# Weight splits in four parts, loads ordered by the release of their buffers, and q, k, v, u groups evicted by one engine

### What does this kernel compute?

```python
def trunk_layer(x, cond, P, l, ctx):
    mod = (jax.nn.silu(cond) @ P['w_mod'][l] + P['b_mod'][l])[:, None, :]
    sh1, sc1, g1, sh2, sc2, g2 = jnp.split(mod, 6, axis=-1)
    h = rmsnorm(x, P['norm1_g'][l]) * (1 + sc1) + sh1
    aq, ak, av, bu, bv, cq, ck, cv, gl = jnp.split(h @ P['w_in'][l], SPLIT_IDX, axis=-1)
    ...
    ob = chunk_gmlp(bu, bv, P['b_v_norm'][l], P['b_ws'][l], P['b_bs'][l])
    ...
    gates = jax.nn.sigmoid(gl.astype(jnp.float32)).astype(x.dtype).reshape(b, s, N_BRANCH, D_MODEL)
    merged = (gates[:, :, 0] * (oa.reshape(b, s, A_Q) @ P['w_a_o'][l])
              + gates[:, :, 1] * (ob @ P['w_b_o'][l])
              + gates[:, :, 2] * (oc.reshape(b, s, C_Q) @ P['w_c_o'][l]))
    x = x + g1 * (merged @ P['w_out'][l])
    h2 = rmsnorm(x, P['norm2_g'][l]) * (1 + sc2) + sh2
    x = x + g2 * expert_choice_moe(h2, P['w_router'][l], P['b_router'][l], P['w_gate'][l], P['w_up'][l], P['w_down'][l])
    return x, new
```

### Which lines change?

- A unit's split is four steps of a quarter each (two of the eight row blocks), spread over several groups of matmuls; the matmuls of a unit's first group wait for each quarter as they come to it.
- The loads of a layer are sorted by the matmul group that frees their place, where they stood in the order of use. The load of VGAIN has its own semaphore and place in that order; in layer 1 four loads, not two, are issued before the wait for the expert output, and in layer 0 the small column loads come after the first five modulation loads.
- Layer 1 starts with 3 modulation steps instead of 8; the others follow in later free positions. The rope tables ("tab") come after the groups of unit 0.
- All "q" groups are emptied by ScalarE; before, VectorE emptied those of odd t.

```diff
+    def part(wu, *parts):
+        return [("w", wu, i) for i in parts] if wu < WU else []
...
     if l:
-        s += [("w", 0), ("w", 1)]
+        s += part(0, 0, 1, 2, 3) + part(1, 0, 1, 2, 3)
...
-        s += [("ms", l, MC - 1), ("w", 0), ("w", 1)]
+        s += [("ms", l, MC - 1)] + part(0, 0, 1, 2, 3)
     else:
-        for i in range(8):
+        for i in range(3):
             s += mod()
         s += [("sq", 0), ("sq", 1)]
-    s += [("tab",), ("ht", 0)]
+    s.append(("ht", 0))
     for t in range(NT):
...
         s.append(("q", 0, t))
+        if l == 0 and t:
+            s += part(1, t - 1)
+    s.append(("tab",))
     for t in range(NT):
         s.append(("q", 1, t))
-        if t == 0:
-            s.append(("w", 2))
...
+        if t:
+            s += part(2, t - 1)
...
-                k = [("g", v, i // 2, i % 2)] + mod() + [("p", v, i // 2, i % 2)]
-                if i == 0:
-                    if QU + v + 1 < WU:
-                        k.append(("w", QU + v + 1))
-                    if v + 1 < GV:
-                        k.append(("wo", v + 1))
+                k = [("g", v, i // 2, i % 2)] + mod()
+                if i >= 2:
+                    k += part(QU + v + 1, 2 * i - 3)
+                k.append(("p", v, i // 2, i % 2))
+                if i in (1, 2):
+                    k += part(QU + v + 1, 2 * i - 2)
+                if i == 2 and v + 1 < GV:
+                    k.append(("wo", v + 1))
...
             s.append(("o", w, t))
-            if t == 0:
-                s.append(("w", QU + GV + w + 1))
-            if w == 0 and t == 2:
-                s.append(("w", WU - 1))
+            if t:
+                s += part(QU + GV + w + 1, t - 1)
+            if w == 0 and t:
+                s += part(WU - 1, t - 1)
...
 def emptied_by_act(k):
-    return k[1] in ("mp", "g") or k[1] == "q" and k[3] % 2 == 0
+    return k[1] in ("mp", "g", "q")
...
-LOADS = [[k for k in ALL if k[0] == l and k[1] in ("mp", "w", "wo")] for l in range(DEPTH)]
+def w_part(k):
+    return k[1] == "w" and k[3] == 0
+def released(k):
+    l, kind = k[:2]
+    first = FG[0, "mp", 0, MC - 1 - EARLY] if l == 0 else -1
+    if kind == "w":
+        b = w_before(l, k[2])
+        return first if b is None or l and k[2] < 2 else b
+    if kind == "mp":
+        if early(k):
+            return FG[0, "mp", 0, k[3] - EARLY] if k[3] >= EARLY else -1
+        return FG[MSLOT[MSN[k] - 1]] if MSN[k] else first
+    if kind == "wo":
+        return FG[l, "p", k[2] - 2, 1, 1] if k[2] >= 2 else FG[l, "mp", l, MC + 1] if l else first
+    return FG[l, "q", 0, NT - 1]
+LOADS = [sorted([k for k in ALL if k[0] == l and (k[1] in ("mp", "wo") or w_part(k))] + [(l, "vgain")], key=released)
+         for l in range(DEPTH)]
...
-                ahead = 2 if l else 0
+                ahead = 4 if l else 0
...
-                        if t == 0:
-                            pe.wait_ge(w_low, W_NO(l, u) + 1)
                         bank = bank_of(key)
...
                         for k in range(KB):
+                            if t == 0 and k % 2 == 0:
+                                pe.wait_ge(w_low, WN[l, "w", u, k // 2] + 1)
...
-                        w_filled(act, l, wu)
-                        w_free(act, l, wu)
-                        copy(WH[s][:, :, :], WR[s][:, :, :]).then_inc(w_high, 1)
+                        if i == 0:
+                            w_filled(act, l, wu)
+                            w_free(act, l, wu)
+                        c = slice(2 * i, 2 * i + 2)
+                        copy(WH[s][:, c], WR[s][:, c]).then_inc(w_high, 1)
```

More of the change, by code:

```diff
@@ L159, in steps @@
             s.append(("q", u, t))
-            if t == 0:
-                s.append(("w", u + 1))
             if t < 4:
                 s += mod()
+            if t:
+                s += part(u + 1, t - 1)
             if u == 2:
@@ L172, in steps @@
         s.append(("q", 4, t))
-        if t == 0:
-            s.append(("w", 5))
         if t == 1:
@@ L178, in steps @@
             s += mod()
+        if t:
+            s += part(5, t - 1)
         if t >= 2:
@@ L186, in steps @@
             k = [("q", u, t)]
[L187 to L190, removed]
             if t < 4:
                 k += mod()
+            if t:
+                k += part(u + 1, t - 1)
+            if t == 2 and u == 6:
+                k.append(("wo", 0))
             if sv:
@@ L516, in build @@
         par_in = sem("par_in")
-        PARS = 11
+        vg_in = sem("vg_in")
+        PARS = 10
         const_ready = sem("const_ready")
@@ L616, in w_free @@
                 eng.wait_ge(fg_done, b + 1)
-        def W_NO(l, wu):
-            return WN[l, "w", wu]
         def raw_of(n):
@@ L670, in load @@
                                      ).then_inc(w_in[w_slot(l, wu)], 16)
+                    elif k[1] == "vgain":
+                        sp.wait_ge(hq_done, l * 4 * NT + 2 * NT)
+                        sp.dma_start(VGAIN[:, :], A["b_v_norm"][l:l + 1].to_broadcast([128, 256])).then_inc(vg_in, 16)
                     else:
@@ L688, in _ @@
                     sp.wait_ge(added, ADDED[l])
[L689 to L692, removed]
                 if l == 0:
@@ L696, in _ @@
                     ahead = EARLY
+                    for d in range(DEPTH):
+                        sp.dma_start(bcol[:, d], A["b_col"][d]).then_inc(col_in, 16)
+                        sp.dma_start(ncol[:, d], A["n_col"][d]).then_inc(col_in, 16)
                 par(ROPE[:, :, :, :], A["rope"])
@@ L708, in _ @@
                     load(k)
-                    if k[1] == "w" and k[2] == 2:
-                        sp.wait_ge(hq_done, l * 4 * NT + 2 * NT)
-                        par(VGAIN[:, :], A["b_v_norm"][l:l + 1].to_broadcast([128, 256]))
                 for m in range(E * FFC):
@@ L928, in _ @@
                         _, v, s, h = tok
-                        if s == 0 and h == 0:
-                            pe.wait_ge(w_low, W_NO(l, QU + v) + 1)
                         bank = bank_of(key)
@@ L933, in _ @@
                         for k in range(KB):
+                            if s == 0 and h == 0 and k % 2 == 0:
+                                pe.wait_ge(w_low, WN[l, "w", QU + v, k // 2] + 1)
                             for i, (a, b) in enumerate(((WH, HTH), (WL, HTH), (WH, HTL))):
@@ L961, in _ @@
                         wu = QU + GV + w0
-                        if t == 0:
-                            pe.wait_ge(w_low, W_NO(l, wu) + 1)
                         bank = bank_of(key)
@@ L967, in _ @@
                         for k in range(KB):
+                            if t == 0 and k % 2 == 0:
+                                pe.wait_ge(w_low, WN[l, "w", wu, k // 2] + 1)
                             for i, (a, b) in enumerate(((MTH, WH), (MTH, WL), (MTL, WH))):
@@ L972, in _ @@
                     elif kind == "ws":
-                        pe.wait_ge(par_in, 16 * (l * PARS + PARS - 1))
+                        pe.wait_ge(par_in, 16 * (l * PARS + PARS))
                         t_bank(key)
@@ L1087, in _ @@
                             pe.wait_ge(f_act, FA[l, "q", 4, 4] + 1)
-                            pe.wait_ge(f_dve, FD[l, "q", 4, 3] + 1)
                         lo, hi = span(u, b)
@@ L1216, in _ @@
                     elif kind == "w":
-                        wu = tok[1]
+                        _, wu, i = tok
                         s = w_slot(l, wu)
-                        w_filled(act, l, wu)
-                        w_free(act, l, wu)
-                        copy(WH[s][:, :, :], WR[s][:, :, :]).then_inc(w_high, 1)
+                        if i == 0:
[3 more added lines that the diff above has]
+                        copy(WH[s][:, c], WR[s][:, c]).then_inc(w_high, 1)
                     elif kind == "wo":
@@ L1246, in _ @@
                     elif kind == "q":
[L1247 to L1256, removed]
+                        _, u, t = tok
+                        act.wait_ge(fg_done, FG[key] + 1)
+                        src = ps[:, 6 + FG[key] % 2, 0:256]
+                        y, c = q_cols(u)
+                        if y == "v":
+                            copy(VS[:, :, t, :, 0:HD], src.rearrange("p (b v d) -> p b v d", b=2, v=2)
+                                 ).then_inc(f_act, 1)
+                        else:
+                            copy({"a": YA, "b": YB, "c": YC}[y][:, t, c:c + 256], src).then_inc(f_act, 1)
                     elif kind == "ns":
@@ L1260, in _ @@
                         y = (YA, YC)[br]
-                        act.wait_ge(f_dve, max([0] + [FD[k] + 1 for k in FD if k[0] == l and k[1] == "q" and k[3] == t
-                                                      and k[2] in ((5, 6), (0, 1))[br]]))
                         act.wait_ge(f_act, max([0] + [FA[k] + 1 for k in FA if k[0] == l and k[1] == "q" and k[3] == t
@@ L1277, in _ @@
                         act.wait_ge(f_act, FA[l, "q", 3, 4] + 1)
```

(11 more changed lines are left out.)

### What did one profiled run look like?

One profiled execution on the slowest core, in us unless ns is written; L12 is line 12 of the kernel. 1 busy time (PEld: TensorE's weight loads), 2 busy tenths in 40 slices (PEclk: granted clock), 3 DMA queues, 4 the chain that ended last, 5 costly groups with the idle time before them and its releaser, 6 DMA issues.

```text
span 2686.8 us, 33332 instructions
## 1 busy us (share of the span) xinstructions
PE 2378.2 (89%) x13977; PEld 1890.7 (70%) x13977; DVE 1607.8 (60%) x1792; ACT 1250.9 (47%) x1284; POOL 344.6 (13%) x197
## 2 busy tenths in 40 slices
PE   5888889989959999999938788899899699999997
PEld 4767778889946666666617677888899466666664
DVE  3433423324559999999725335233345699999995
ACT  3233223322237777777613323233231477777774
POOL 0000000000021222222110000000000222222221
PEclk9989998989969999999959889889899699999999
DMA  5322222121379999999632311111233799999993
GB/s 212 128 95 86 84 93 106 38 84 62 140 291 374 385 389 386 389 387 387 234 115 99 127 71 44 42 44 44 78 113 141 293 373 387 389 390 390 389 386 130
DMA packets 67542, 563.89 MB, mean 210 GB/s; under 512 B 13392, under 2 KB 15296, under 8 KB 30784
## 3 DMA queue, kind: packets, MB, share of 16 engines
q1 hardware_dynamic: 51488, 512.05, 49.1%
q0 software_dynamic: 14464, 44.46, 5.7%
q10 hardware_dynamic: 1440, 5.24, 0.5%
HBM read 540.09 MB, written 21.63 MB: 209 GB/s over the span
## 4 chain that ended last, share of the span: by engine, by line
PE 78%; DVE 8%; DMA 6%; ACT 3%; issue 3%; SPq 1%; POOL 0%; DVEq 0%; ACTq 0%; POOLq 0%
PE ps L1168 39%; PE ps L935 13%; PE ps L924 7%; PE ps L953 4%; PE ps L969 3%; DMA MW<-in_w_mod 3%; PE ps L1091 3%; PE ps L894 2%; DMA WR<-in_w_in_out 2%; PE ps L1141 1%; PE ps L867 1%; DVE WL L1467 1%; ACT WH L1180 1%; SPq L682 1%; PE ps L1068 1%
## 5 line engine op out<-in xcount | busy, mean ns | idle before, releaser
L1744 DVE TENSOR_TENSOR w_lo<-ER,w_hi 128x2048 fp32r<-128x2048 f32 x378 | 857.2, 2288 | 112.1 <-ACT w_hi L1180 111.5
L1180 ACT ACTIVATE w_hi<-ER 128x2048 fp32r<-128x2048 f32 x384 | 736.0, 1918 | 204.0 <-PE ps L1168 197.7
L1168 PE MATMUL ps<-w_hi,xT 128*80 128x512 f32 x2048 | 568.8, 395 | 2.1 <-DVE xT L1752 2.1
L1168 PEld LDWEIGHTS ps<-w_hi,xT 128*80 128x80 f32 x2048 | 301.9, 149 | 164.6 <-DVE xT L1752 2.6
L1168 PE MATMUL ps<-w_lo,xT 128*80 128x512 f32 x1024 | 319.1, 393 | 0.0
L1168 PE MATMUL ps<-w_hi,hT 128*80 128x512 f32 x1024 | 290.8, 397 | 2.3 <-DVE hT L1752 2.3
L935 PE MATMUL ps<-HTH,WH 128*128 128x320 f32 x768 | 254.5, 331 | 2.9 <-ACT GS L1343 2.9
L935 PE MATMUL ps<-HTH,WL 128*128 128x320 f32 x768 | 249.3, 325 | 0.0
L935 PE MATMUL ps<-HTL,WH 128*128 128x320 f32 x768 | 248.6, 324 | 0.0
L1168 PEld LDWEIGHTS ps<-w_lo,xT 128*80 128x80 f32 x1024 | 152.2, 149 | 85.4 <-issue 1.6
L1168 PEld LDWEIGHTS ps<-w_hi,hT 128*80 128x80 f32 x1024 | 150.6, 150 | 82.2 <-DVE hT L1752 2.7
(11 more groups left out here) (258 smaller groups left out, 3716.9 us busy)
## 6 DMA issues: line engine op xcount, KB each, us to landing
ER<-in_w_gate SPq DMA_DIRECT2D x64, 2048.0 KB, 11.7
ER<-in_w_up SPq DMA_DIRECT2D x64, 2048.0 KB, 11.5
ER<-in_w_down SPq DMA_DIRECT2D x64, 2048.0 KB, 9.9
WR<-in_w_in_out SPq DMA_DIRECT2D x46, 1024.0 KB, 4.9
MW<-in_w_mod SPq DMA_DIRECT2D x40, 1024.0 KB, 4.9
MWE<-in_w_mod SPq DMA_DIRECT2D x8, 1024.0 KB, 9.3
x_norm<-XM POOLq DMA_DIRECT2D x10, 512.0 KB, 3.0
M<-g_rows POOLq DMA_DIRECT2D x8, 512.0 KB, 8.4
```

What stands on the lines that cost most here:

```text
L1168: last = nc.tensor.matmul(ps[0:CT, bank + h], lhs[:, a, 2 * q + k], w[:, n % UB, k, 512 * h:512 * h + 512], start=q == 0 and k == 0 and i ...
L1180: copy = lambda out, src, **kw: nc.scalar.activation(out, src, ACT.Copy, **kw)
L1744: TT(w_lo[:, n % UB], raw_of(n)[2], w_hi[:, n % UB].bitcast(f32), ALU.subtract).then_inc(lo_ready, 1)
```

### What were the times without the change?

| | before |
|---|---|
| median of three runs | 2693.68 us |
| profiled execution | 2688.64 us |
| its span in the trace | 2686.8 us |
| TensorE matmul busy | 2378.2 us (89%) |
| VectorE busy | 1607.8 us (60%) |
| ScalarE busy | 1250.9 us (47%) |

### Did it help?

The changed kernel takes 2578.76 us (median of four runs, 2571.19 to 2580.14) against 2694.51 us of the kernel before, timed with it.

What follows compares the result with a forecast made beforehand. TensorE, busy 89% of the span, was taken as the bound; 38 - 4 + 20 + 12 + 6 + 4 - 8 = 68 us, about 75 with less held up, gave 2617 us, range 2580 to 2650.

Steps and rivals of the forecast that it cites:

- Start of layer 1: Between layer 0's scatter and layer 1's first q matmul: some 38 us gone, less 4 for two modulation groups running later.
- Other waits for modulation weights: TensorE's modulation-weight waits outside layer 1's start, 30 us: with loads ordered by release, 20 of them gone.
- Cost of more split instructions: Attention stretch: four times as many split instructions and 28 more evictions on ScalarE cost some 8 us.
- less holding up: A little less held up behind whole splits, raising the summed gain from 68 to about 75 us.
- Load wait in the gates and outputs: Gates: some 6 us lost per layer while ScalarE sits on a load, 12 gained; output units, perhaps 6.
- Start of layer 0: First layer: q can start before the whole split, whose low half alone takes 2.29 us; 4 us gained.
- The danger named, ScalarE stretching the attention stages: Two attention stages of some 400 us each stretch by 11%, ending near 2706 us; slower had chance 0.03.

### Why was the prediction right in direction and too small in size?

**The main cause of the gain is that modulation weights are no longer waited for: 65 of some 117 us.** With the loads back in the order of use and layer 1's start of eight modulation steps put back, the kernel took 2642.83 us (ratio to the kernel before 0.9808 against 0.9566), and TensorE waited 15.4 us for these weights in each q stretch again. **The second is that the splits are cut in quarters and spread: 35 to 46 us.** With whole splits at their old places it took 2619.8 us, 46 us more by the ratio (0.9738) and 41 by the medians; its trace was 34.6 us longer. A few us of this are another term's, as in that kernel ScalarE also waits for the loads as early as before, behind which TensorE's gates waited 2.1 and 1.6 us, and the projection weights are split where they were before. With VectorE emptying the odd q groups again the kernel took 2578.41 us (ratio 0.9583, the intervals overlap), so no effect of that part is shown. By the traces the first two make 63.7 and 34.6 of the 108.6 us that the span became shorter; 7.5 us more lie at the start of layer 0, which no run undid.

- **Start of layer 1: right.** The forecast was 38 us less between the scatter of layer 0 and the first q group of layer 1, and 4 given back. That time went from 50.4 to 14.7 us, 35.7 less. With layer 1's start alone put back the kernel took 2602.58 us, 30 us more by the ratio, and this part became 32.9 us longer: four loads of 4.9 us and four groups of 1.98 us in a row, behind the issue of the parameters.
- **Other waits for modulation weights: right in mechanism, the term was too small.** The forecast was that 20 of 30 us go, by loads that no longer queue behind a weight load whose place is taken. The 30 were read too low: 35.3 of layer 1's 52.3 us of waits stood at its start, not 39, which leaves 17.0 there and 16.7 in layer 0. All of them went. With the order of loads and layer 1's start undone together the q stretches grew by 19.0 and 17.5 us, 36.5 together. That is more than the waits themselves, 15.4 us in each: the matmuls also ran slower. TensorE was busy in the two stretches for 177.9 and 178.4 us then, against 172.4 and 174.3 in the changed kernel. After an 8.21 us load two q groups took 6.79 us, a later one 3.10. The granted clock of the two stretches was 0.91 and 0.89 before, 0.94 and 0.92 after, and 0.91 and 0.90 with both parts undone, as shares of full speed and means over the clock's two levels, 1.2 and 2.4 GHz.
- **Cost of more split instructions: the step that failed.** The forecast said "Four times as many split instructions, and 28 more evictions on ScalarE, cost some 8 us in the attention stretch", and the sum gave back 7 for less holding up, so the cutting was put at about nothing where it was worth 35 to 46 us. In fact the attention stretches became 11.2 and 5.5 us shorter, although a quarter costs more than a fourth of the whole. One subtraction on VectorE took 687 ns on average, against 2288 for a whole unit, so 125.0 us for all in place of 105.2. That busy time stood on an engine that was busy for 62% of the span; what counted was how long the split stands in front of a step that TensorE waits for. With whole splits at their old places TensorE waited up to 5.5 us for the row maxima in layer 0's attention, with spread quarters at most 1.9, and the attention stretches were 9.5 and 8.3 us longer. The q stretches were 3.6 and 6.9 us longer, the first of which is hardly more than the 3.3 us by which a stretch differed that an edit did not touch.
- **Load wait in the gates and outputs: too large.** The forecast took 12 us for gates that wait while ScalarE sits on a load, and 6 us for the same at the outputs. TensorE had been idle for only 2.26 us at layer 0's load and 0.6 at layer 1's, since a gate and a projection more ran during it; the four stretches of gates' rest, outputs and top-k together became 5.5 us shorter. The step that failed was to take the chain's next gate for the next instruction of TensorE.
- **Start of layer 0: 7.5 us in place of 4.** The forecast counted that q can start before the whole split. In the trace of before, the split of unit 1 (its load landed 40.28 us into the span, its low half took 2.29 us) and then the rope tables, 4 us of VectorE, stood between the split of unit 0 and the first norm; after, both come later. The forecast had not counted the tables there. This is read from the two traces, and no run undid it.
- **The danger named, ScalarE stretching the attention stages, did not come.** The forecast's way to a slower kernel was that all evictions and the part waits on ScalarE make these stages 11% longer. ScalarE was busy for 22 us more in all, and both attention stretches became shorter. (The expert stages, put at half of the time, take 1110 of 2687 us; the sum does not use that.)

The median ended 1.24 us below the range: the terms that were too small, the quarters and the modulation waits, outweigh the two of gates and outputs that were too large. That it came out so close to the range is in part luck, since errors of some 12 us and of 35 and more stood against each other.

The windows of the two q stretches carry the clock: first two of before, then two of after (us, busy times of the engines, granted clock, DMA share, GB/s).

```profile
52.50:268.20 215.70, 178.38 (x1306) 155.47 (x1307) 91.26 (x184) 72.91 (x122) 5.96 (x11) 0.91 0.27 99
1404.50:1623.30 218.80, 181.51 (x1306) 157.89 (x1307) 91.23 (x184) 72.94 (x122) 5.71 (x11) 0.89 0.27 97
```

```profile
45.00:240.50 195.50, 172.38 (x1306) 151.18 (x1307) 94.14 (x207) 81.07 (x158) 5.98 (x11) 0.94 0.29 102
1326.30:1522.70 196.40, 174.27 (x1307) 152.69 (x1307) 91.34 (x203) 79.10 (x154) 5.77 (x11) 0.92 0.30 104
```

For the same matmuls TensorE is busy for 6.0 and 7.2 us less (the first number after each length): part of the gain is clock, not idle time. The Trainium skill, in "TensorE: Matmul & The Clock Gate", section "HAM oscillation — how this bites in real kernels", says that waits for a DMA between groups of matmuls let the clock fall and the next group start slow. The traces here agree: the clock rose from 0.91 to 0.94 and from 0.89 to 0.92 when the waits went, and was 0.91 and 0.90 when they were put back.

### What carries over to other kernels?

When one engine issues all loads in order, and each waits for its place, sort them by the event that frees the place: a load whose place is free must not stand behind one whose place is not. Where an engine that is not the bottleneck does long side work between short steps that the bottleneck waits for, cut the side work into pieces and spread them; here that paid although its busy time grew by a fifth. Two changes that hide the same wait must be undone together: undone alone, the order of loads seemed to be worth 6 us in the q stretch of layer 1, with the start undone too it was 17.5.

### What was not expected?

- Busy time was a poor guide to the cost of the split: VectorE's share of it rose from 105.2 to 125.0 us, and the kernel gained 35 to 46 us by cutting and spreading it.

```profile
L1495 DVE TENSOR_TENSOR WL<-WR,WH 128x512 fp32r<-128x512 f32 x184 | 125.0, 687 | 207.9 <-ACT WH L1209 207.6
```

- From the two sizes, 687 ns for 512 elements per partition and 2288 for 2048, an estimate of the fixed part of one such subtraction is 687 - (2288 - 687) / 3 = 153 ns. ScalarE's copy took 622 and 1906 ns (medians), which gives 194 ns.
- Four quarters in a row at one place were about as slow as one whole split there (ratios 0.9706 and 0.9738, intervals overlapping), so at one place the number of instructions hardly mattered, and the place did.
